# A quarter of the compressed-cache pages moves to GpSimd's DMA queue

### Which function is being tuned?

```python
past_kc = cc_l[page_table, :, 0].reshape(bs, -1, N_KV, HEAD_DIM)   # pages of 128 tokens
past_vc = cc_l[page_table, :, 1].reshape(bs, -1, N_KV, HEAD_DIM)
...
xb = x_raw.reshape(B, Tk // CMP_BLOCK, CMP_BLOCK, N_KV, HEAD_DIM) + pe[:, None, :]
return jnp.einsum('bnlgd,lde->bnge', xb, w)       # 32 tokens become one block
```

### What was edited?

POOL gets pages 24 to 31 of every buffer, in one group of 8. SP gets pages 0 to 11 and ACT pages 12 to 23, each in two groups of 6 (before: two groups of 8). POOL's pages have semaphores of their own, `s_pp`, and PE waits for both. POOL's loads of iteration 0 stand behind its three small loads and ahead of the wait for the line (L496), both buffers; its loads of iterations 1 to 7 stand behind the issue of `band` (L504).

```diff
+        s_pp = [ctx.enter_context(nc.semaphore(f"cp_software_pages{b}")) for b in range(2)]
...
-        HALF, AT_ONCE = NPG // 2, 8
+        SHARES = ((0, 12, 6), (12, 12, 6), (24, 8, 8))
...
-                with eng.Fori(0, HALF // AT_ONCE) as j:
-                    base = j * AT_ONCE + HALF * side
+                first, n_pages, at_once = SHARES[side]
+                with eng.Fori(0, n_pages // at_once) as j:
+                    base = j * at_once + first
...
-                                      d["cache_cmp"][ds(page, 1)].rearrange("a p k n -> (a p) k n")).then_inc(s_pg[b], 16)
+                                      d["cache_cmp"][ds(page, 1)].rearrange("a p k n -> (a p) k n")).then_inc((s_pp if side == 2 else s_pg)[b], 16)
...
                 pool.dma_start(cmask[:], d["cmask"]).then_inc(s_cm, 16)
+                pool.wait_ge(s_c, ONE + 16)
+                load_pages(pool, 2, 0)
                 pool.wait_ge(s_line, 3)
...
                 pool.dma_start(t["band"][:], src).then_inc(s_band, 16)
+                with pool.Fori(0, NIT - 1) as i:
+                    load_pages(pool, 2, i + 1)
...
-                        pe.wait_ge(s_pg[b], ONE + 16 * NPG * (i + 1))
+                        pe.wait_ge(s_pg[b], ONE + 16 * 24 * (i + 1))
+                        pe.wait_ge(s_pp[b], 16 * 8 * (i + 1))
```

More of the change, by code:

```diff
@@ L480, in load_pages @@
                 plain(eng)
-                with eng.Fori(0, HALF // AT_ONCE) as j:
-                    base = j * AT_ONCE + HALF * side
+                first, n_pages, at_once = SHARES[side]
+                with eng.Fori(0, n_pages // at_once) as j:
+                    base = j * at_once + first
                     pages = [eng.value_load(ptab[0:1, ds(i * (2 * NPG) + (base + (NPG * b + x)), 1)], min_val=0,
-                                            max_val=d["cache_cmp"].shape[0] - 1) for x in range(AT_ONCE)]
+                                            max_val=d["cache_cmp"].shape[0] - 1) for x in range(at_once)]
                     for x, page in enumerate(pages):
                         eng.dma_start(pg[b][:, ds(base + x, 1)].rearrange("p a k n -> p (a k) n"),
-                                      d["cache_cmp"][ds(page, 1)].rearrange("a p k n -> (a p) k n")).then_inc(s_pg[b], 16)
+                                      d["cache_cmp"][ds(page, 1)].rearrange("a p k n -> (a p) k n")).then_inc((s_pp if side == 2 else s_pg)[b], 16)
         with nc.Block() as block:
```

### What does the profiler show before the change?

How to read it: one execution, slowest core, us unless ns; L and a number is a source line. 1 busy time by engine, 2 the same in 40 slices (tenths; PEclk the granted TensorE clock), 3 DMA queues, 4 the chain that set the end, 5 groups by cost and what they waited for, 6 DMA issues and landing times.

```text
span 4492.1 us, 63082 instructions
## 1 busy us (share of the span) xinstructions
PE 4032.9 (90%) x24550; PEld 3424.1 (76%) x24550; DVE 1124.8 (25%) x2811; ACT 800.1 (18%) x1553; POOL 206.9 (5%) x253
## 2 busy tenths in 40 slices
PE   8999995444899999945799999999999999999999
PEld 6888884444677777735688888888888888888888
DVE  4344331102766555510110003100021000210001
ACT  1100000000666666610100001100011000110000
POOL 0010000000100000000100000000000000000000
PEclk9999997767999999965799999999999999999999
DMA  4101007665111110022332222322223222222221
GB/s 159 43 12 50 24 15 240 193 188 164 27 20 18 16 13 9 6 57 57 113 113 75 75 75 94 113 79 75 75 94 113 75 75 77 90 81 77 75 75 66
DMA packets 214144, 348.16 MB, mean 78 GB/s; under 512 B 41383, under 2 KB 141536, under 8 KB 212713
## 3 DMA queue, kind: packets, MB, share of 16 engines
q1 hardware_dynamic: 162328, 292.76, 20.7%
q10 hardware_dynamic: 50697, 43.79, 3.2%
q0 software_dynamic: 864, 7.85, 0.5%
HBM read 312.51 MB, written 36.56 MB: 78 GB/s over the span
## 4 chain that ended last, share of the span: by engine, by line
PE 51%; DMA 0%; POOL 0%; ACT 0%; SPq 0%; DVE 0%; issue 0%; ACTq 0%; POOLq 0%
PE ps_t L1547 26%; PE ps_t L1571 25%; PE ps_hs L1540 0%; DMA w_ring<-in_w_tail 0%; POOL h_square_sum L1681 0%; SPq L1489 0%; ACT L1631 0%; DVE ff L1716 0%; ACT h_square_sum L1631 0%; ACT h_square L1635 0%; DVE ff L1722 0%; DVE h L1723 0%; SPq L1486 0%; SPq L1485 0%; SPq L1478 0%
## 5 line engine op out<-in xcount | busy, mean ns | idle before, releaser
L1571 PE MATMUL ps_t<-h_gained,w_ring 128*128 128x257 f32 x5120 | 1111.2, 379 | 0.0
L1571 PEld LDWEIGHTS ps_t<-h_gained,w_ring 128*128 128x128 f32 x5120 | 966.0, 189 | 143.8
L1547 PE MATMUL ps_t<-ff,w_ring 128*128 128x257 f32 x4096 | 888.5, 379 | 0.0
L1547 PEld LDWEIGHTS ps_t<-ff,w_ring 128*128 128x128 f32 x4096 | 772.8, 189 | 115.1
L319 PE MATMUL ps_z<-x_gained,w_in_sb 128*128 128x257 f32 x2816 | 620.4, 380 | 21.2 <-DVE x_gained L355 21.2
L319 PEld LDWEIGHTS ps_z<-x_gained,w_in_sb 128*128 128x128 f32 x2816 | 532.9, 189 | 103.2 <-issue 22.3
L958 ACT ACTIVATE PT_pr<-ps_p 128x384 f32<-128x384 f32 (+4 forms) x576 | 256.4, 497 | 220.9 <-PE ps_p L905 200.4
L1707 DVE SCALAR_TENSOR_TENSOR ff<-ps_t,rstd_h 128x514 f32<-128x514 f32 x128 | 88.8, 694 | 785.5 <-PE ps_t L1571 785.5
L569 PE MATMUL ps_cmp<-pages,w_cmp_sb 128*64 128x128 f32 x2048 | 147.6, 318 | 119.9 <-DMA pages<-in_cache_cmp 119.9
L940 ACT ACTIVATE S_pr<-S_pr,nmax_pr 128x640 f32<-128x640 f32 (+15 forms) x256 | 251.1, 982 | 21.8 <-DVE nmax_pr L1053 19.7
L1547 PE MATMUL ps_t<-mix_chunk,w_ring 128*128 128x257 f32 x1024 | 230.8, 387 | 26.0 <-DMA w_ring<-in_w_tail 23.3
(11 more groups left out here) (244 smaller groups left out, 2536.4 us busy)
## 6 DMA issues: line engine op xcount, KB each, us to landing
w_ring<-in_w_tail SPq DMA_DIRECT2D x328, 512.0 KB, 3.4
pages<-in_cache_cmp SPq DMA_DIRECT2D x256, 128.0 KB, 3.3
pages<-in_cache_cmp ACTq DMA_DIRECT2D x256, 128.0 KB, 3.7
w_in_sb<-in_w_in SPq DMA_DIRECT2D x22, 512.0 KB, 13.9
x_chunk<-in_xT SPq DMA_DIRECT2D x16, 514.0 KB, 7.0
mix_chunk<-scratch_mixT SPq DMA_DIRECT2D x4, 2056.0 KB
x_chunk_t<-in_xT SPq DMA_DIRECT2D x4, 2056.0 KB
out_yT<-h SPq DMA_DIRECT2D x32, 257.0 KB
```

Of the source, the lines that this page charges most:

```text
L1547: mm = pe.matmul(zp[zi][:, hh, 0:HF], w[:, i], src[:, k, hh * HF:(hh + 1) * HF], start=(first and i == 0), stop=(final and i == len(ks) - ...
L1571: mm = pe.matmul(zp[m % 3][:, hh, 0:HF], w[:, k], a[:, k, hh * HF:(hh + 1) * HF], start=(k == 0), stop=(k == KT - 1), skip_group_check=True)
```

### How fast was the old version?

| | |
|---|---|
| runs | 4495.2 us median of 3 (4488.69 to 4501.18) |
| profiled execution | 4493.93 us, of which the span 4492.1 |
| the stage `compress` | about 698 to 1090 us of the span |
| busy share in the whole span | PE 90%, DVE 25%, ACT 18%, POOL 5% |
| DMA | 348.16 MB, mean 78 GB/s over the span |

### What was predicted before the run?

The issue streams of SP and ACT were taken to bound `compress`. A period of 34.5 instead of 44.37 us, less POOL's late start, put (1, 7) 57.6 us earlier: 4493.93 to 4436.3, stated as 4437, range 4415 to 4490.

### Did it help?

Run time went down by 1.6%.

The changed kernel takes 4423.16 us in the median (4420.09 to 4426.45, 4 runs), against 4491.94 before (4488.24 to 4501.18, 4 runs): a ratio of 0.9844, with an interval of 0.9826 to 0.9862. Forecast were 4437, in a range from 4415 to 4490.

What follows compares the result with a forecast made beforehand.

Steps and rivals of the forecast that it cites:

- What bounds the kernel: In `compress`, the instruction streams of SP and ACT, not buffers or DMA engines, set the 44 us iteration.
- Fewer pages on SP and ACT: Each gives up 8 of 32 pages an iteration; ACT sets the period, 34.5 instead of 44.37 us.
- Nothing else takes over: Below 34.5 us an iteration: PE needs 20 to 21, the DMA engines 26.8, and no buffer wait enters.
- The pages on POOL: POOL's page loads cost 14.5 us a buffer, between 12.7 and 22.5; 29 an iteration, hidden behind ACT.
- POOL's chain is pushed back: At the start, POOL's sixteen pages delay line and `band`; (0, 1) begins at 799.5, 11 us late.
- POOL as the bound: Rival: POOL's price a buffer exceeds 16.4 us, and the gain falls from 57 to 0 at 20.0; chance 0.17.
- POOL standing still: Rival: POOL's stream stops for each DMA, 22.5 us a buffer, kernel slower at 4534; chance 0.13.
- The DMA engines as the bound: Rival: three streams only queue up at the DMA engines, no change at 4494; chance 0.10.
- The rule on issuing engines: Skill rule against the change: several issuing engines save only issue time, usually small; without its exception nothing gained, 4494.

Runs made afterwards that it cites:

- the one with idle lookups: The changed kernel with SP and ACT reading 8 page numbers for each group but issuing 6 pages, the other lookups thrown away: 4463.62 us, ratio 0.9934.

### Why was the prediction right, point by point?

*What bounds the kernel.* Right. The run without lookups, the one with idle lookups, and the shares of 4 and 8 pages agree: ACT's period falls by 9.9 us for 8 pages, 1.24 a page, and the time by 36 us for 4 pages and 69 for 8. The DMA engines had more to spare than the part ahead of the prediction says: in slices 7 to 10 the page has them at 5 to 7 tenths, not at 6 to 10.

Two of the rows behind it prove nothing, though. I read 17 ns for the wait on `s_done` as "no wait". Line L1748 of the changed kernel, POOL alone, 777 to 778.5 us:

```profile
L1748 POOLq EVENT_SEMAPHORE  x1: 17/17/17, 777.3 to 777.3; - x1
```

Nor does SP's one run of 200 pages show it, since such a wait doesn't break a run in the timeline. That SP didn't wait is shown by the starts of its issues: from the last of a group to the first of the next it takes 6.7 us across the wait for buffer 1 (827.6 to 834.3) and 6.9 within a buffer (816.8 to 823.7); across the wait for buffer 0 it is 7.3, with the turn of the loop.

*Fewer pages on SP and ACT.* Right: 34.47 against 34.5. That ACT was the slower one was not so before the change: the 270.36 us hold the issues of 25 groups but the lookups of only 24, so a group's end on SP is 0.68 us and not 0.41, and SP's iteration was 44.3 us, level with ACT's. It did no harm, as ACT's term was measured whole, and SP's 32.8 would have become 33.9, still under 34.5.

*Nothing else takes over.* Right, with less to spare than I said at the DMA engines: 0.82 x 34.47 = 28.3 us an iteration, not 26.8.

*The pages on POOL.* Hidden, as forecast, but the price was off. I took 14.5 us a buffer, from a drain that I read as work. Measured are 11.0 from the freed buffer (777.2) to the end of the last issue (788.2) in the changed kernel, below my lower bound of 12.7, and at most 0.82 us a page behind the issue.

*POOL's chain is pushed back.* This is the term that was mis-sized, and with it the 11 us by which the gain was underrated. "They are worked off at 781 + 14.5 = 795.5 and land by about 799.5" did not come about. POOL's sixteen pages were out by 719.9 and not 735.5, the line was spread by 755.0 and not 766.5, and the next pages were issued from 769.05, held up by the buffer (freed at 763.1) and their lookups, not by work for `band`. (0, 1) began at 783.4, 16 us before my 799.5, and (1, 7) 15.0 us before my 1018.8. PE did not wait for POOL there, as I had said it would: POOL's pages for (0, 1) had landed at 779.0, those of SP and ACT at 783.3, by the trace's record of the page semaphores. Of the 15.0, 11.6 were there by (0, 2), begun at 817.43 and not 829; the five iterations behind it gave 1.0 and the last step, 14.8 instead of 17.3, the other 2.5. The stretch behind the stage took back 5.0 (below): 57.6 + 15.0 - 5.0 = 67.6, the difference of the spans.

*The rivals.* POOL as the bound exists: at 16 pages it is past the point where the change turns into a loss. At 8 it is far from it. POOL standing still is excluded: the issues go out 0.6 us apart. The DMA engines as the bound are excluded for the kernel before by the run without lookups.

*The rule on issuing engines.* The Trainium skill, "DMA: Bandwidth & Descriptors", section "Issuing engines are not separate DMA queues", holds as far as it says that more issuing engines save only issue time: the run on two queues without lookups was the fastest of all. This kernel is outside the section's "usually small": at the 318 GB/s of that run a page of 128 KB occupies the DMA engines for 0.41 us, by my estimate, and a stream for 1.23 to 1.30, of which 0.54 to 0.56 are the issue and the rest the lookup.

### What carries over to other kernels?

When a queue issues without a pause and the DMA engines are idle for a third of the time, price the whole stream for one transfer, lookups included, by the starts of consecutive instructions; moving transfers to another engine's stream was here worth that price, until the next stream, the round of a buffer or the DMA engines bound. Let the engine that takes them over do its lookups before it waits for the buffer, so that the DMA engines have work while the other streams look up, and put its first loads ahead of a chain that nobody is waiting for. Don't take the length of a drain or of a wait's own row for work or for waiting.

### What did the runs show of the hardware that was not expected?

*Packets.* The profile's line on the packets, for the kernel before and for the changed one:

```profile
DMA packets 214144, 348.16 MB, mean 78 GB/s; under 512 B 41383, under 2 KB 141536, under 8 KB 212713
DMA packets 201856, 348.16 MB, mean 79 GB/s; under 512 B 41383, under 2 KB 125152, under 8 KB 200425
```

*The clock behind the stage.* From the start of (1, 7) to the end of the span the kernel before takes 3415.7 us and the changed one 3420.7, with the same work. Two windows at the start of the prompt's stage show where most of it goes. The kernel before:

```profile
1108.80:1128.80 20.00, 12.23 (x68) 7.96 (x68) 11.35 (x42) 6.90 (x21) 2.90 (x8) 0.53 0.49 66
1128.80:1148.80 20.00, 15.72 (x120) 9.00 (x118) 13.68 (x61) 11.58 (x47) 4.06 (x8) 0.84 0.24 27
```

The changed kernel, the same stretch of the work:

```profile
1036.80:1056.80 20.00, 12.23 (x68) 7.95 (x68) 11.35 (x42) 6.87 (x21) 2.89 (x8) 0.50 0.49 66
1056.80:1076.80 20.00, 18.26 (x92) 9.96 (x90) 10.57 (x51) 9.70 (x40) 0.00 (x0) 0.50 0.23 27
```

In the second window the granted clock had risen to 0.84 before the change; after it, it stayed at 0.50, the 1.2 GHz level, and PE did 92 matmuls instead of 120. PE had been busy for 12.2 of the 20 us ahead of it in both. Why it rose later isn't settled. Over the profiled executions of this study the same remainder lies between 3412.5 and 3421.8 us and doesn't follow the stage that was changed, so the runs don't show the 5 us to be an effect of the change.
